# First expert layer: round 0 between the shared gate-ups, the shared down in eight halves over rounds 1 to 4

**Profile.** The page is one execution under the profiler, slowest core; times in us unless marked ns, Lnnn a source line. Parts: engine busy times, 40 slices in busy tenths (PEclk is TensorE's granted clock), DMA queues, the critical chain, the costliest instruction groups (busy, mean ns, idle before and its releaser), DMA issues. The chain is left out here.

```text
span 1803.7 us, 23097 instructions
## 1 busy us (share of the span) xinstructions
PE 1650.2 (91%) x8503; PEld 725.9 (40%) x8503; DVE 580.0 (32%) x1357; ACT 298.9 (17%) x679; POOL 206.4 (11%) x197
## 2 busy tenths in 40 slices
PE   5999998999999999999998699988799899898898
PEld 3544444454333333434333244454333233233232
DVE  3041775464222122222111552475322122122122
ACT  2001443230111111111111121173000000000001
POOL 0300442001111111111110000030100000000000
PEclk9999999999999999999999799999899899899999
DMA  9523993066999999999999952203999999999994
GB/s 348 168 74 117 355 323 104 32 250 238 421 400 406 419 416 402 402 412 399 417 413 404 371 203 92 95 1 108 414 402 394 419 412 415 420 418 419 417 411 178
DMA packets 127265, 563.94 MB, mean 313 GB/s; under 512 B 17738, under 2 KB 23321, under 8 KB 77104
## 3 DMA queue, kind: packets, MB, share of 16 engines
q1 hardware_dynamic: 108768, 515.40, 71.6%
q0 software_dynamic: 17248, 43.62, 6.3%
q10 hardware_dynamic: 1136, 3.43, 0.5%
HBM read 553.10 MB, written 26.83 MB: 322 GB/s over the span
## 5 line engine op out<-in xcount | busy, mean ns | idle before, releaser
L1837 PE MATMUL ps<-wb,pool 128*32 128x512 f32 (+2 forms) x2608 | 496.2, 608 | 19.5 <-issue 19.5
L1837 PEld LDWEIGHTS ps<-wb,pool 128*32 128x32 f32 (+2 forms) x2608 | 160.4, 126 | 309.8 <-issue 309.8
L1851 DVE TENSOR_TENSOR ffn_hid<-ffn_sg,ps 128x256 f32<-128x256 f32 x71 | 29.9, 421 | 570.3 <-ACT ffn_sg L1845 570.3
L1881 PE MATMUL ps<-pool,ffn_hidT 128*32 128x512 f32 (+2 forms) x584 | 164.1, 597 | 3.4 <-DVE ffn_hidT L1866 2.3
L1881 PE MATMUL ps<-hT,ffn_hidT 128*32 128x512 f32 (+2 forms) x680 | 156.5, 597 | 5.6 <-DVE ffn_hidT L1866 3.3
L1744 POOL DMA_INDIRECT pool<-h_rows,ffn_index x71 | 73.5, 1036 | 613.4 <-DVE ffn_index L1794 318.7
L2555 PE MATMUL ps<-wb,hT 128*128 128x512 f32 x320 | 141.1, 603 | 1.6 <-issue 1.6
L1845 ACT ACTIVATE ffn_sg<-ps 128x256 f32<-128x256 f32 x71 | 27.2, 383 | 573.8 <-PE ps L1837 573.8
L1908 PE MATMUL ps<-x_res,rw 128*128 128x512 f32 x224 | 114.1, 613 | 0.9 <-DVE x_res L1920 0.9
L1881 PE MATMUL ps<-sh_wd,ffn_hidT 128*32 128x512 f32 (+2 forms) x272 | 100.1, 596 | 2.0 <-DVE ffn_hidT L1866 1.5
L1807 PE MATMUL ps<-const,pool 128*128 128x128 f32 x568 | 91.0, 284 | 10.1 <-DMA pool<-h_rows,ffn_index 8.0
(11 more groups left out here) (336 smaller groups left out, 1756.6 us busy)
## 6 DMA issues: line engine op xcount, KB each, us to landing
wb<-in_expert_w_gate_dram SPq DMA_DIRECT2D x108, 1024.0 KB, 13.1
wb<-in_expert_w_up_dram SPq DMA_DIRECT2D x108, 1024.0 KB, 19.0
pool<-in_expert_w_down_dram SPq DMA_DIRECT2D x52, 1024.0 KB, 19.6
hT<-in_expert_w_down_dram SPq DMA_DIRECT2D x52, 1024.0 KB, 18.2
wb<-in_ada_w_dram SPq DMA_DIRECT2D x24, 2048.0 KB, 10.9
sh_wd<-in_expert_w_down_dram SPq DMA_DIRECT2D x24, 1024.0 KB, 19.7
wb<-in_diff_w_in_dram SPq DMA_DIRECT2D x6, 2048.0 KB, 17.4
mix_yr<-y_rows SPq DMA_DIRECT2D x6, 2048.0 KB, 15.5
```

What stands on the lines that cost most here:

```text
L1837: mm = nc.tensor.matmul(core.ps[lo:lo + width, gu_bank(n), :], xT[:, n % 2, k, lo:lo + width], w[:, k], start=k == 0, stop=k == KD - 1, sk ...
L1851: nc.vector.tensor_tensor(hid[:, n % 2, :], sg[:, n % 2, :], core.ps[:, gu_bank(n), F:2 * F], ALU.mult).then_inc(hid_ready, 1)
L1881: mm = nc.tensor.matmul(core.ps[lo:lo + width, down_bank(half), :], hidT[:, n % 2, k, lo:lo + width], wd_at(q % DR, half, k), start=k == 0 ...
```

**Old kernel.**

| What | Value |
|---|---|
| median of 3 runs | 1804.05 us (1801.62 to 1805.14) |
| profiled execution, its own time | 1805.48 us |
| span of the profile | 1803.7 us |
| PE busy | 1650.2 us, 91% |
| DVE busy | 580.0 us, 32% |
| DMA, mean over the span | 313 GB/s |
| gate-ups of all rounds (L1837, weights in `wb`) | 496.2 us in 2608 instructions |
| granted clock of TensorE, mean | 0.975 |

**Computes.**

```python
def moe_ffn(h, router_w, router_bias, w_gate, w_up, w_down, sh_gate, sh_up, sh_down):
    scores = sigmoid(h @ router_w)
    _, idx = top_k(scores + router_bias, 8)
    s_sel = take_along_axis(scores, idx)
    gates = s_sel / sum(s_sel) * 2.5
    # for each expert e and each token t that chose it
    #   y[t] += gate * ((silu(h[t] @ w_gate[e]) * (h[t] @ w_up[e])) @ w_down[e])
    shared = (silu(h @ sh_gate) * (h @ sh_up)) @ sh_down
    return routed + shared

# first layer, for the context tokens and the latent tokens
xc = xc + g_fc * y[:, :L]
x = x + g_f * y[:, L:]
```

**Modification.** Everything below is for the first layer alone; the second keeps its order.

- On TensorE, round 0 (turn of its rows and gate-up) goes between the shared gate-ups of tiles 2 and 3. A shared gate-up counts as a position in one common sequence with the rounds (`pos_shared`, `pos_round`), with two PSUM banks taking turns. The token placement for the first four rounds stands between halves of the gate-up of tile 1.
- The shared down of the four tiles is cut into eight halves of 512 columns; rounds 1 to 4 do two each, in PSUM bank 7. The four hidden tiles are kept until then, two in the router's weights and two in the shared gate-up's.
- From round 6 on, the gate-up of the next round begins with one of its eight chunks ahead of the down of the round before.
- Both halves of the next gathered tile are turned ahead of the hidden tile, the second half first, and VectorE copies the turned hidden tile before the gathered half that it takes.
- The sync queue loads gate-up 0 to 3, down 0 and 1, gate-up 4 and 5, down 2 to 5, and then gate-up and down in turn. Before, it was gate-up 0 to 3, down 0 to 3, and then in turn. The first eight downs use four places, and only the later ones the place of the shared down weight.

```diff
+        if last:
+            sh_hidden = [hidT[:, i] for i in range(NT)]
+        else:
+
+            early_T = sw.rw[:].rearrange("p k e -> p (k e)").rearrange("p (i k c) -> p i k c", i=2, k=KF)
+            at_T = 2 * D + NT * SLOTS
+            late_T = shared_wgu[:, at_T:at_T + 2 * F].rearrange("p (i k c) -> p i k c", i=2, k=KF)
+            sh_hidden = [early_T[:, 0], early_T[:, 1], late_T[:, 0], late_T[:, 1]]
+            sh_prod = shared_wgu[:, at_T + 2 * F:at_T + 2 * F + D].rearrange("p (i d) -> p i d", i=2)
...
+        X_HALVES = (0, 1) if last else (1, 0)
+        x_end_turned = xb_turned if last else xa_turned
+        HEAD_ROUNDS = 6
+        EARLY_CHUNK = KD // 2
+
+        def chunks_early(n):
+            return () if last or n < HEAD_ROUNDS else (EARLY_CHUNK,)
+
+        def chunks_rest(n):
+            return tuple(k for k in range(KD) if k not in chunks_early(n))
+
+        def pos_shared(i):
+
+            return i if last else (0, 1, 2, 4)[i]
+
+        def pos_round(n):
+
+            return n if last else 3 if n == 0 else n + 4
+
+        D_FOURS = 0 if last else 8
+        d_slot, d_turn, d_prev, _users = [], [], [], {s: [] for s in range(DR)}
+        for q in range(E):
+            s = q % DR if last else q % 4 if q < D_FOURS else (q - D_FOURS - 1) % DR
+            d_slot.append(s)
+            d_turn.append(len(_users[s]))
+            d_prev.append(_users[s][-1] if _users[s] else None)
+            _users[s].append(q)
 
...
+        def pe_shared_half(pe, j):
+
+            i, half = j // 2, j % 2
+            if j == 0:
+                pe.wait_ge(wd_in, 16)
+                pe.wait_ge(sums_used, 1)
+            else:
+                pe.wait_ge(sh_scaled, j)
+            pe.wait_ge(sh_hidT, pos_shared(i) + 1)
+            pe.wait_ge(index_ready, 3 if j >= 6 else 2)
+            for k in range(KF):
+                mm = nc.tensor.matmul(core.ps[:, 7, :], sh_hidden[i][:, k, :], sw.wd[:, k, half * 512:(half + 1) * 512],
+                                      start=k == 0, stop=k == KF - 1)
+            mm.then_inc(sh_down, 1)
+
+        def dve_shared_half(dve, j):
+
+            i, half = j // 2, j % 2
+            t, cols = tiles[i], slice(half * 512, (half + 1) * 512)
+            dve.wait_ge(sh_down, j + 1)
+            if j >= 2:
+                dve.wait_ge(sh_added, j - 1)
+            nc.vector.tensor_tensor(sh_prod[:, j % 2, :], core.ps[:, 7, :], r.ffn_gate[:, r.streams.index(t // 2), cols],
+                                    ALU.mult).then_inc(sh_scaled, 1)
+            dve.wait_ge(sh_scaled, j + 1)
+            nc.vector.tensor_tensor(core.x[:, t, cols], core.x[:, t, cols], sh_prod[:, j % 2, :], ALU.add).then_inc(sh_added, 1)
 
...
             if q >= GU:
-                sp.wait_ge(gu_ready, plan.last(q - GU) + 1)
+                sp.wait_ge(gu_ready, pos_round(plan.last(q - GU)) + 1)
             elif q >= EARLY:
 
                 sp.wait_ge(sh_gu, NT)
             r.load_gate_up(sp, q, r.expert(sp, q))
 
         def sp_down(sp, q):
-            if q >= DR:
-                sp.wait_ge(down1_ready, plan.last(q - DR) + 1)
+            if d_prev[q] is not None:
+                sp.wait_ge(down1_ready, plan.last(d_prev[q]) + 1)
             elif q < 2:
 
                 sp.wait_ge(scratch_free, 1)
             elif q < 4:
 
-                sp.wait_ge(sh_gu, NT)
+                sp.wait_ge(sh_gu, pos_shared(NT - 1) + 1)
             else:
 
-                sp.wait_ge(sh_down, NT)
-            sp.dma_start(wd[q % DR], r.of(r.down_src, r.expert(sp, q))).then_inc(d_in[q % DR], 16)
+                sp.wait_ge(sh_down, NT if last else 2 * NT)
+            sp.dma_start(wd[d_slot[q]], r.of(r.down_src, r.expert(sp, q))).then_inc(d_in[d_slot[q]], 16)
 
...
-        def pe_gate_up(pe, n):
-            for q in plan.begins(n):
-                pe.wait_ge(gu_in[q % GU], 32 * (q // GU) + 32)
-            pe.wait_ge(xa_ready, n + 1)
+        def pe_gate_up(pe, n, chunks):
+            begins = chunks[0] == (chunks_early(n) + chunks_rest(n))[0]
+            if begins:
+                for q in plan.begins(n):
+                    pe.wait_ge(gu_in[q % GU], 32 * (q // GU) + 32)
+                if last and n >= 1:
+                    pe.wait_ge(hid_ready, n)
+                elif pos_round(n) >= 2:
+                    pe.wait_ge(hid_ready, pos_round(n) - 1)
+            if min(chunks) < KD // 2:
+                pe.wait_ge(xa_ready, n + 1)
             pe.wait_ge(xb_ready, n + 1)
-            if last and n >= 1:
-                pe.wait_ge(hid_ready, n)
-            elif n >= 2:
-                pe.wait_ge(hid_ready, n - 1)
-            for k in range(KD):
+            for k in chunks:
                 for q, lo, width in plan.tiles(n):
                     w = wgu[q % GU].rearrange("p i (k f) -> p k i f", f=F)
                     mm = nc.tensor.matmul(core.ps[lo:lo + width, gu_bank(n), :], xT[:, n % 2, k, lo:lo + width], w[:, k],
-                                          start=k == 0, stop=k == KD - 1, skip_group_check=True, tile_position=(0, lo))
-            mm.then_inc(gu_ready, 1)
+                                          start=begins and k == chunks[0], stop=k == KD - 1, skip_group_check=True,
+                                          tile_position=(0, lo))
+            if chunks[-1] == KD - 1:
+                mm.then_inc(gu_ready, 1)
 
...
                 for q in range(EARLY):
                     sp_gate_up(sp, q)
-                for q in range(STREAM):
-                    sp_down(sp, q)
-                for q in range(EARLY, E):
-                    if q == GU:
-                        over = overflow(sp)
-                    sp_gate_up(sp, q)
-                    if q - LAG < E - 2:
-                        sp_down(sp, q - LAG)
-                for q in range(E - 2, E):
-                    sp_down(sp, q)
+                if last:
+                    for q in range(STREAM):
+                        sp_down(sp, q)
+                    for q in range(EARLY, E):
+                        if q == GU:
+                            over = overflow(sp)
+                        sp_gate_up(sp, q)
+                        if q - LAG < E - 2:
+                            sp_down(sp, q - LAG)
+                    for q in range(E - 2, E):
+                        sp_down(sp, q)
+                else:
+                    for q in range(2):
+                        sp_down(sp, q)
+                    over = overflow(sp)
+                    for q in range(4, 6):
+                        sp_gate_up(sp, q)
+                    for q in range(2, 6):
+                        sp_down(sp, q)
+                    for q in range(6, E):
+                        sp_gate_up(sp, q)
+                        if q < E - 2:
+                            sp_down(sp, q)
+                    for q in range(E - 2, E):
+                        sp_down(sp, q)
...
-                dve_shared_take(dve, 0)
-                if NT > 2:
-                    dve_shared_hidden(dve, 2)
-                dve_shared_take(dve, 1)
-                dve_info(dve, 0, link)
-                if NT > 2:
-                    dve_shared_hidden(dve, 3)
+                if last:
+                    dve_shared_take(dve, 0)
+                    dve_shared_take(dve, 1)
+                    dve_info(dve, 0, link)
+                else:
+                    dve_shared_hidden(dve, 0)
+                    dve_info(dve, 0, link)
+                    dve_shared_hidden(dve, 1)
+                    dve_shared_take(dve, 0)
 
                 dve.wait_ge(cap_sum, 1)
                 link(nc.vector.tensor_copy(caps[:], core.ps[:, 7, 448:448 + E]))
@@ -2296,34 +2406,46 @@
                 link(nc.vector.tensor_reduce(one[:, 0:1], hits[:], AX, ALU.max))
                 link(nc.vector.tensor_scalar(one[:, 1:2], one[:, 0:1], 0.0, None, ALU.max))
                 nc.vector.tensor_copy(longest[:], one[:, 1:2]).then_inc(longest_ready, 1)
-                for i in range(NT):
-                    if i == NT - 1:
-                        dve_take_x(dve, 0)
-                    dve_shared_add(dve, i)
-                    if i + 2 < NT:
-                        dve_shared_take(dve, i + 2)
+                if last:
+                    for i in range(NT):
+                        if i == NT - 1:
+                            dve_take_x(dve, 0)
+                        dve_shared_add(dve, i)
+                else:
+                    dve_take_x(dve, 0)
+                    dve_shared_take(dve, 1)
+                    dve_shared_hidden(dve, 2)
+                    dve_hidden(dve, 0)
+                    dve_hot(dve, 1)
+                    dve_shared_take(dve, 2)
+                    dve_shared_hidden(dve, 3)
+                    dve_info(dve, 1, link)
+                    dve_take_hidden(dve, 0)
+                    dve_take_x(dve, 1)
+                    dve_shared_take(dve, 3)
 
                 over = overflow(dve)
-                for n in range(R):
```

(117 more changed lines are left out.)

87 lines of the change are left out of this document (45 added, 42 removed).

**After the run.**

| What | Before | After |
|---|---|---|
| median | 1804.60 us, 4 runs (1801.62 to 1808.38) | 1833.85 us, 4 runs (1831.75 to 1835.65) |
| span of the profile | 1803.7 us | 1830.0 us |
| PE busy | 1650.2 us | 1650.7 us |
| DMA, mean over the span | 313 GB/s | 308 GB/s |

A forecast was written before the change was run, and what follows sets the result against it. Transfers (DMA share 1.01) and TensorE (92 of 100 us busy) were both taken as full, with transfers setting the gain: 1804 - 13 = 1791 us, range 1782 to 1800.

The forecast's parts named there:

- the forecast's sum: Whole kernel: about 13 us off in the first layer, nothing behind it changed, 1804 - 13 = 1791 us.
- gate-up loads restart some 17 us earlier, for 10 to 14 us of lead: Before round 0: its gate-up ends near 418 us, not 435.1 us; a shorter hole stays, leaving 10 to 14 us.
- The first hole in the transfers: Just before round 0, 410 to 440 us: transfer share falls to 0.81, 0.13 and 0.30, about 17.6 us lost.
- its way to the other side: Round 0 makes TensorE wait for gathered rows, shared halves in rounds 1 to 4 delay slots: 1808 us; slower 0.08.
- the lead counts once TensorE has waits to win back: TensorE, 500 to 1000 us: same work, up to 18.5 us of waits to win back, more than the lead.
- the transfers then set the size: First layer: TensorE's room exceeds the transfers' lead, so the lead sets the gain, about 13 us.
- the early chunk and the order of turns win back waits of 10.7 us: TensorE, 500 to 1000 us: these should cover most of the 10.7 us of waits for the hidden tile.
- the 7.8 us before gate-ups: TensorE's waits before gate-ups, 500 to 1000 us: the lead should shorten them; part of the 18.5 us of room.

**Why the prediction was wrong.**

The forecast was 1791 us, 13 us faster; the change made the kernel about 28 us slower, 1833.85 against 1804.60 us.

**The main cause is one wait of the sync queue, for which the forecast's sum had no term.** The forecast let the loads run on once they had restarted, and looked only at when the gate-up places come free. Down load 8 goes into the place of the shared down weight, and so it waits for the last of the eight shared halves, which the change moves to the end of round 4. The queue stood there from 461.4 to 504.8 us (42.3 us of wait), with the gate-up loads 9 and 10 of round 6 behind it, and the share of the transfers fell to 0.38 and 0.14 between 470 and 500 us. A wait of the same load for the end of round 4, put into the kernel before with nothing else touched, lasted 29.8 us and made that kernel slower by a ratio of 1.0079 (1.0052 to 1.0107). With the halves done by the end of round 2 and all loads and places as changed, the wait fell to 10.7 us and the ratio from 1.0156 to 1.0074. Added and taken away, it is worth some 14 to 15 us, about half of the loss. Taken away in another way, with the first twelve downs on the four other places, it gave back only 10 us in the time (ratio 1.0103). There the trace has some 14 us back by round 6 and loses 6 us of them in the later rounds, of which more below. The Trainium skill ("DMA: Bandwidth & Descriptors", section "Anatomy of one DMA") says that any wait on a semaphore happens on the issuing sequencer, and that the DMA engines themselves don't wait. The trace agrees: no load of this queue was issued in those 43 us, though places for other gate-ups were free.

**The step that gate-up loads restart some 17 us earlier, for 10 to 14 us of lead, was mis-sized.** Round 0's gate-up ended at 424.1 us and not near 418 us, since TensorE stood 11.46 us for its gathered rows. The gather had its indices at 392.7 us but went out at 402.1 us, when the rows that it reads had been written to DRAM; four experts' gate-up weights were moving at the same time. The first hole in the transfers shrank by 3 us only, from 17.6 to 14.5 us. With gate-up loads 2 and 3 held back until the rows are written, the wait fell to 5.4 us or less and the time by 6 to 7 us, in three comparisons (ratio 1.0103 to 1.0069, 1.0107 to 1.0069, and 1.0055 to 1.0021). The prediction had named this stall, with the shared halves delaying the places, as its way to the other side, at 1808 us; it came, but it is the smaller part.

**The step that the lead counts once TensorE has waits to win back, and that the transfers then set the size, was wrong in kind.** A lost 17.6 us of transfer time is not 17.6 us of the kernel when the ring behind it is short. The four gate-up places are all full or in use until round 5's gate-up ends, whatever the order of gate-ups and downs. That moment is set by TensorE's work ahead of it, which the change only rearranged: round 5's gate-up ended at 499.1 us before, 511.1 us in the changed kernel, and 509.3 us where down 8's wait was taken away by using four places for eleven downs. In the kernel before, TensorE was busy for 114.4 of the 119.1 us from 380 us to that moment, so it could have come at most 4.7 us earlier; and the transfers, at a share of 0.98 from 480 to 500 us, had by then loaded nearly all that the places could hold. A lead of 10 to 14 us had no room there. One kernel shows what becomes of it: with gate-up loads 2 and 3 held back until the rows are written, and the first twelve downs on four places, the transfers lost only 5.1 us ahead of 440 us, but 13.9 us between 460 and 505 us, and the ratio was 1.0069. No kernel that kept the new order took less time than the one before, the best at 1.0021 (1.0007 to 1.0034). So the hole before round 0 was largely idle time that the ring and TensorE's work allowed, and filling it was worth nothing that could be shown.

**The step that the early chunk and the order of turns win back waits of 10.7 us was right about the waits and wrong about the time.** The waits for the hidden tile went from 10.7 us to nothing in the list. But the later rounds are held by transfers (mean share 1.00 from 545 to 985 us, before and after), and TensorE's time returned as waits for weights, 35.2 us in all, 11.8 us of them in the one wait ahead of round 6 that the stop at down 8 caused. (For the 7.8 us before gate-ups that the forecast added to its room the rows name nothing that TensorE waited for; that the lead would shorten them was an assumption.) Worse, the early chunk stands ahead of the down of the round before: where its weights are late, the down is late, and the place that this down sets free is late too. In two kernels with the halves in rounds 1 and 2, one with the early chunk and one without, the longest such wait of the queue was 7.6 us and 1.9 us, the transfers moved 404 and 410 GB/s, and the 36 rounds to the end of the layer took 478 and 469 us. TensorE's mean granted clock was 0.96 and 1.00 there, and the share of this in the 9 us is not separated. In the times the early chunk costs 3 to 5 us in two comparisons (1.0156 to 1.0132 and 1.0074 to 1.0055), whose intervals overlap; the traces show its mechanism, the size in the whole time is less sure.

The parts add up. Taking away in turn most of the wait at down 8, the early chunk and most of the wait for the rows brings the ratio from 1.0156 to 1.0074, 1.0055 and 1.0021. The 0.2% that remain, some 4 us, lie ahead of round 6: counted from the layer's first gate-up load, round 5's gate-up ends at 127.9 us in that last kernel and at 122.0 us in the kernel before, and the 36 rounds behind it take 469.1 and 470.0 us. TensorE still waited 5.3 us for the first gathered rows there; that this is the whole of the rest was not tested.

**What to carry to other kernels.**

When work is moved later, list what its operands' buffers are used for next: a load that waits for the last reader sits in an in-order queue, and everything behind it waits as well, needed or not. A hole in the transfers is a gain only if the consumer sets buffers free in time to use it, so compare the moment when the ring runs full, not only when loads restart. And work pulled ahead of a buffer's last reader, such as a chunk that needs the next weights, delays the release of that buffer whenever its own input is late.

**What the runs showed that was not expected.**

An idle TensorE came back slower. In the 11.46 us wait for the gathered rows the granted clock fell, and the half of a shared gate-up behind it took 4.86 us instead of 3.60 us for the same eight matrix products just before. The stretches of the changed kernel, with the clock as the third number from the end:

```profile
390.00:400.00 10.00, 8.46 (x36) 3.53 (x34) 3.96 (x16) 0.38 (x1) 0.00 (x0) 1.00 1.02 424
400.00:410.00 10.00, 0.00 (x0) 0.00 (x0) 0.00 (x0) 0.00 (x0) 4.12 (x4) 0.54 1.01 416
```

The mean of 0.54 lies near the lower of the clock's two levels (1.2 GHz of 2.4 GHz). The turn of the gathered rows between the two took 1.97 us, and the same turn for round 2's rows at 444.46 us took 1.16 us. So a wait of 11.46 us cost some 13.5 us there (11.46 + 1.26 + 0.81). The kernel before with the added wait at down 8 shows it again: TensorE stood for 11.3 us, the granted clock of the stretch from 510 to 515 us was 0.50, and round 6's gate-up behind it took 9.63 us instead of 7.07 us.
